# Head zero's preparation in another order: slabs as k, v, q, half of v's projection beside the late tiles of x, products of ones that nothing reads

## The edit

The slabs of head 0 are loaded and multiplied as k, v, q instead of k, q, v, and the second slab is loaded behind the third tile of x. TensorE issues 20 products of ones on ones at the start, which nothing reads. Of v's first half, the products of tile k are issued among the first slab's products for the late tiles (`VALUES_AT`); the second group of b and a products moves behind the sum of squares. VectorE takes two taps of k's convolution ahead of the copy of b and a, q's taps later, `x0` ahead of the scaling of beta and the decays' columns; GpSimd's copy of x's window waits for the last sum of squares. In the startup the decays' products come ahead of k's sums of squares. GpSimd says after each half that gamma times beta is ready, where it said so once. ScalarE's SiLU of q moves behind the window decays.

```diff
-SLABS = [("k", 0), ("q", 0), ("v", 0), ("k", 1)]
+SLABS = [("k", 0), ("v", 0), ("q", 0), ("k", 1)]
 for _h in range(1, HEADS):
...
 PREP_AT = {"level3c": "decay", "level4a": "sumsq_k", "level4c": "decay_win", "level5a": "kk"}
-PREP = ("sumsq_k", "decay", "decay_win", "kk", "sumsq_q")
+PREP_START = ("decay", "sumsq_k", "decay_win", "kk", "sumsq_q")
 TWO_CHAIN_STEPS = ("level3c", "level4c")
...
             for k in range(KT):
-                if k < 2:
-                    slab(k)
+                if k in (0, 3):
+                    slab(k // 3)
                 sp.dma_start(x_in_sb[:, k, :], x_k[k]).then_inc(x_in[k], 16)
...
                 if h:
-                    pool_.wait_ge(S["gamb_done"], h)
+                    pool_.wait_ge(S["gamb_done"], 2 * h)
                 for odd in range(2):
...
                     last = pool_.tensor_tensor(gam[:, c], gam[:, c], beta_m[:, c], ALU.mult)
-                last.then_inc(S["gamb_done"], 1)
+                    if n % 2:
+                        last.then_inc(S["gamb_done"], 1)
                 pool_.wait_ge(S["gwin_exp"], h + 1)
...
             pool_.wait_ge(S["cols_in"], 16)
-            pool_.wait_ge(S["sq_x"], KT)
+            pool_.wait_ge(S["ssum_step"], KT - 1)
             pool_.tensor_tensor(xwn[:, :, :], x_in_sb[:, :, R0:SEQ], bc(cols[:, COL_NORM1:COL_NORM1 + KT], PROJ), ALU.mult)\
...
                     .then_inc(S["x_hi"], 1)
-                if k == 0:
+                if k == 2:
                     act.wait_ge(S["slab_hi_done"], 1)
                     slabs_to(2)
-                else:
+                if k:
                     square(k - 1)
...
             silu_k(0)
-            silu_q(0)
             act.preload_act_table_set(LN_EXP_SET)
-            for step in PREP:
+            for step in PREP_START:
                 prep(0, step)
...
                     slabs_to(5)
+                    silu_q(0)
                     silu_v(0)
...
                         prep(h, "sumsq_q")
-                    elif step in PREP and h + 1 < HEADS:
+                    elif step in PREP_START and h + 1 < HEADS:
                         prep(h + 1, step)
...
             for k in range(KT):
-                if k == 1:
+                if k == 3:
                     first_slab_lo(1)
...
             mean_counts()
-            for gp in range(2):
-                dve.reciprocal(inv_cnt[:, gp, :], inv_cnt[:, gp, :]).then_inc(S["cnt_done"], 1)
+            dve.reciprocal(inv_cnt[:, 0, :], inv_cnt[:, 0, :]).then_inc(S["cnt_done"], 1)
             taken = {}
...
             dve.tensor_tensor(ba_T, bank(6, 2), rstd_row[:, :], ALU.mult).then_inc(S["ba_evac"], 1)
-            evacuate_to(1)
+            evacuate_to(2)
+            conv_taps(dve, 0, "kk", taken)
             dve.wait_ge(S["ba_T_mm"], 1)
...
                .then_inc(S["ba_done"], 1)
-            evacuate_to(2)
             dve.wait_ge(S["ba_done"], 1)
...
                .then_inc(S["sc_dve"], 1)
-            conv_taps(dve, 0, "k", taken)
             dve.wait_ge(S["sc_dve"], 1)
...
             dve.tensor_scalar(sc[:, 1, :, :], sc[:, 1, :, :], 0.0, None, ALU.max).then_inc(S["sc_dve"], 1)
-            evacuate_to(3)
-            conv_taps(dve, 0, "k", taken)
             dve.wait_ge(S["sc_dve"], 10)
...
             dve.tensor_tensor(sc[:, 1, :, :], sc[:, 1, :, :], sc[:, 3, :, :], ALU.add).then_inc(S["sc_dve"], 1)
-            conv_taps(dve, 0, "k", taken)
             dve.wait_ge(S["sc_dve"], 13)
...
                .then_inc(S["g_split"], 1)
-            conv_taps(dve, 0, "qqqq", taken)
+            conv_taps(dve, 0, "k", taken)
             evacuate_to(FIRST + 1)
...
             dve.tensor_scalar(neg_beta[:, :, :], beta[:, :, :], -1.0, None, ALU.mult).then_inc(S["beta_tabs"], 1)
-            conv_taps(dve, 0, "vvv", taken)
+            conv_taps(dve, 0, "qqqqvvv", taken)
             def scale_columns(h):
...
                 elif step == "kk":
-                    dve.wait_ge(S["gamb_done"], h + 1)
+                    dve.wait_ge(S["gamb_done"], 2 * h + 1)
                     lmat = lmats[h % 2]
...
                     dve.wait_ge(S["kk_mm"], 2 * h + 2)
+                    dve.wait_ge(S["gamb_done"], 2 * h + 2)
                     dve.tensor_tensor(gam[:, halfc(1)], bank(PREP_BANKS[1]), gam[:, halfc(1)], ALU.mult)\
...
                         scale_columns(h)
-            for step in PREP:
-                prep(0, step)
-                if step == "sumsq_q":
-                    dve.wait_ge(S["ex_done"], 1)
-                    dve.wait_ge(S["beta_tabs"], 2 + HEADS)
-                    dve.tensor_tensor(beg[:, :, :], beta_in[:, :, :], ex[:, 0, :, :], ALU.mult).then_inc(S["sc_dve"], 1)
-                    dve.wait_ge(S["sc_dve"], 15)
-                    scale_columns(0)
-                evacuate_to(STARTUP_EVAC[step])
-                if step == "decay":
-                    conv_taps(dve, 0, "v", taken)
-                elif step == "decay_win":
-                    for gp in range(2, PG):
-                        dve.reciprocal(inv_cnt[:, gp, :], inv_cnt[:, gp, :]).then_inc(S["cnt_done"], 1)
...
+            for step in PREP_START:
+                prep(0, step)
+                evacuate_to(FIRST + 1)
+                if step == "decay":
+                    conv_taps(dve, 0, "v", taken)
+                elif step == "decay_win":
+                    for gp in range(1, PG):
+                        dve.reciprocal(inv_cnt[:, gp, :], inv_cnt[:, gp, :]).then_inc(S["cnt_done"], 1)
             dve.wait_ge(S["masks_c"], 4 * QUADS)
             x0(0)
+            dve.wait_ge(S["ex_done"], 1)
+            dve.wait_ge(S["beta_tabs"], 2 + HEADS)
+            dve.tensor_tensor(beg[:, :, :], beta_in[:, :, :], ex[:, 0, :, :], ALU.mult).then_inc(S["sc_dve"], 1)
+            dve.wait_ge(S["sc_dve"], 15)
+            scale_columns(0)
             evacuate_to(PASS_END[0])
...
                         mask_diagonals(h)
-                    elif step in PREP and h + 1 < HEADS:
+                    elif step in PREP_START and h + 1 < HEADS:
                         prep(h + 1, step)
...
+            def first_values(k):
+                last = split_product(bank(2), slab_hi[:, 1, blk(k)], slab_lo[:, 1, blk(k)],
+                                     xw_hi[:, k, halfc(0)], xw_lo[:, k, halfc(0)], k == 0, k == KT - 1)
+                if k == KT - 1:
+                    last.then_inc(S["dense_done"], 1)
             def split_product(out_, w_hi, w_lo, a_hi, a_lo, first, final):
...
+            pe.wait_ge(S["mask_done"], 1)
+            for _ in range(WARM_UP):
+                pe.matmul(bank(4)[:, 0:P], ones[:, :], ones[:, :], start=True, stop=True)
             for k in range(KT):
...
                     first_products(k)
-                if k % 4 == 3:
+                if k == 3:
                     ba_products(k)
+                    pe.wait_ge(S["slab_lo_done"], 2)
+                for values in VALUES_AT.get(k, ()):
+                    first_values(values)
             pe.wait_ge(S["ssum_step"], KT - 1)
-            pe.wait_ge(S["mask_done"], 1)
             for half in range(2):
...
             last.then_inc(S["ssum_mm"], 1)
+            ba_products(KT - 1)
+            first_values(KT - 1)
             def small_products(b, left, right):
...
-            at = [INDEX["k", 0, 1] + 1, 0]
+            at = [INDEX["v", 0, 0] + 1, 0]
...
             dense(STARTUP_FIRST, PASS_END[0])
-            for step in PREP:
+            for step in PREP_START:
                 prep(0, step)
...
                         prep(h, "sumsq_q")
-                    elif step in PREP and h + 1 < HEADS:
+                    elif step in PREP_START and h + 1 < HEADS:
                         prep(h + 1, step)
...
-BA_AT, STARTUP_FIRST = 33, 51
-STARTUP_FILL = {"sumsq_k": 14, "decay": 6, "decay_win": 4, "kk": 6, "sumsq_q": 0}
-STARTUP_EVAC = {"sumsq_k": FIRST + 1, "decay": FIRST + 2, "decay_win": FIRST + 2, "kk": FIRST + 2, "sumsq_q": FIRST + 2}
+WARM_UP = 20
+VALUES_AT = {3: (0,), 4: (1, 2), 5: (3, 4), 6: (5,), 7: (6,)}
+BA_AT, STARTUP_FIRST = 16, 52
+STARTUP_FILL = {"decay": 3, "sumsq_k": 4, "decay_win": 2, "kk": 6, "sumsq_q": 0}
```

## The program it belongs to

```python
h = rmsnorm(x, norm1_w)                       # x: (1024, 1024) float32
proj = h @ w_in                               # q, k, v, z of four heads, b, a, pooled channels
qkv = silu(causal_dwconv(proj[:, :1536], conv_w))       # four taps
q = l2norm(q) * 128 ** -0.5; k = l2norm(k)    # heads of 128
beta = sigmoid(b)
g = -exp(a_log) * softplus(a + dt_bias)
# chunks of 64 tokens, per head
G = cumsum(g)
gamma = exp(where(incl, G_i - G_j, -inf))
a_mat = where(strict, (k @ k.T) * beta * gamma, 0) + eye
u, w = triangular_solve(a_mat, [v * beta, k * (beta * exp(G))])
# a scan over the chunks with a 128x128 state gives o
x = x + concat(rmsnorm(o) * silu(z), pooled) @ w_out
h = rmsnorm(x, norm2_w)
x = x + (silu(conv(h @ w_up)_gate) * conv(h @ w_up)_value) @ w_down
return rmsnorm(x, final_norm_w)
```

## Where the time went without the edit

| | |
|---|---|
| time, median of 3 runs | 398.89 us (397.33 to 413.7) |
| profiled execution | 397.99 us, span of the slowest core 396.3 us |
| spans of the eight cores | 390.3 to 396.3 us |
| TensorE matmul busy | 358.4 us, 90% of the span |
| VectorE busy | 243.2 us, 61% |
| ScalarE busy | 180.0 us, 45% |
| GpSimd busy | 153.5 us, 39% |
| TensorE busy from 0 to 10 us | 0.34 us |
| TensorE busy from 60 to 80 us | 14.79 us of 20 |
| chain that ended last, by engine | PE 68%, DVE 15%, DMA 6%, issue 5%, ACT 5% |

### Its profile

One profiled execution on the slowest core, in us unless ns is written; L12 is line 12 of the kernel. 1 busy time (PEld: TensorE's weight loads), 2 busy tenths in 40 slices (PEclk: granted clock), 3 DMA queues, 4 the chain that ended last, 5 costly groups with the idle time before them and its releaser, 6 DMA issues.

```text
span 396.3 us, 9039 instructions; the slowest of 8 cores (390.3 to 396.3 us)
## 1 busy us (share of the span) xinstructions
PE 358.4 (90%) x3666; PEld 309.1 (78%) x3666; DVE 243.2 (61%) x556; ACT 180.0 (45%) x357; POOL 153.5 (39%) x184
## 2 busy tenths in 40 slices
PE   0789998699999998899989989999799999999992
PEld 0556886578878787687888879899699999999991
DVE  7899897684976848949585663425733333333333
ACT  2884248135546344343644516413544444444443
POOL 8518456910891225800044210000444444444440
PEclk9999999699999989999999999999899999999998
DMA  7931100100920012000034212899978999998001
GB/s 214 326 145 56 53 2 1 55 2 6 337 86 2 2 56 105 2 2 4 2 108 147 68 56 56 239 338 330 327 246 308 319 309 320 322 319 310 35 0 53
DMA packets 13033, 56.13 MB, mean 142 GB/s; under 512 B 1728, under 2 KB 3008, under 8 KB 9920
## 3 DMA queue, kind: packets, MB, share of 16 engines
q1 hardware_dynamic: 12704, 55.40, 41.5%
q10 hardware_dynamic: 288, 0.16, 0.4%
HBM read 55.03 MB, written 0.52 MB: 140 GB/s over the span
## 4 chain that ended last, share of the span: by engine, by line
PE 68%; DVE 15%; DMA 6%; issue 5%; ACT 5%; POOL 1%; SPq 0%; DVEq 0%
PE ps L1554 19%; PE ps L1864 18%; PE ps L1458 3%; PE ps L1418 3%; DMA big<-in_w_out 3%; DVE rstd_row L1026 3%; PE ps L1420 3%; PE ps L1419 3%; PE ps L1668 3%; DMA big<-in_xT 2%; PE ps L1565 2%; PE ps L1628 2%; PE ps L1638 1%; PE ps L1510 1%; PE ps L1517 1%
## 5 line engine op out<-in xcount | busy, mean ns | idle before, releaser
L656 POOL TENSOR_TENSOR slab_lo<-ring,slab_hi 128x1024 fp32r<-128x1024 f32 x22 | 51.9, 2358 | 101.0 <-ACT slab_hi L938 101.0
L1864 PEld LDWEIGHTS ps<-kv,ring 128*128 128x128 f32 x672 | 78.9, 191 | 1.9
L1864 PE MATMUL ps<-kv,ring 128*128 128x130 f32 x672 | 79.0, 275 | 0.0
L1383 DVE SCALAR_TENSOR_TENSOR raw<-ps,cols,raw 128x128 f32<-128x128 f32 x84 | 29.4, 351 | 53.1 <-ACT raw L949 51.6
L1554 PE MATMUL ps<-xw_hi,slab_hi 128*128 128x512 f32 (+1 forms) x120 | 49.6, 413 | 0.0
L1554 PE MATMUL ps<-xw_hi,slab_lo 128*128 128x512 f32 (+1 forms) x120 | 48.0, 400 | 0.0
L1554 PE MATMUL ps<-xw_lo,slab_hi 128*128 128x512 f32 (+1 forms) x120 | 47.8, 398 | 0.0
L552 POOL TENSOR_TENSOR gam<-gam,beta_m 128x256 f32<-128x256 f32 x16 | 11.4, 744 | 69.4 <-ACT gam L746 69.4
L949 ACT ACTIVATE raw<-ps,cols 128x128 f32<-128x128 f32 x42 | 19.1, 457 | 33.9 <-PE ps L1864 33.9
L412 DVE SCALAR_TENSOR_TENSOR kv<-raw,cols,kv 128x1023 f32<-128x1023 f32 (+2 forms) x24 | 33.6, 1399 | 0.3
L1554 PE MATMUL ps<-xwn,stage 128*128 128x146 f32 x176 | 26.8, 295 | 0.4 <-DMA stage<-in_w_in 0.4
(11 more groups left out here) (308 smaller groups left out, 731.0 us busy)
## 6 DMA issues: line engine op xcount, KB each, us to landing
ring<-in_w_up SPq DMA_DIRECT2D x22, 1024.0 KB, 7.1
ring<-in_w_down SPq DMA_DIRECT2D x22, 512.0 KB, 8.1
stage<-in_w_in SPq DMA_DIRECT2D x20, 512.0 KB, 3.6
big<-in_xT SPq DMA_DIRECT2D x8, 512.0 KB, 12.2
big<-in_w_out SPq DMA_DIRECT2D x1, 2560.0 KB, 12.9
big<-in_w_out SPq DMA_DIRECT2D x1, 1536.0 KB, 10.3
xwn<-in_xT SPq DMA_DIRECT2D x1, 520.0 KB, 4.3
inverse<-in_final_norm_w SPq DMA_DIRECT2D x1, 512.0 KB, 25.4
```

What stands on the lines that cost most here:

```text
L656: pool_.tensor_tensor(down_lo[:, g % 2, :], ring_down(g), down_hi[:, g % 2, :].bitcast(F32), ALU.subtract)\
L1383: dve.scalar_tensor_tensor(y, up[:, LEAD - tap:WIN - tap], cols[:, c + LEAD - tap:c + LEAD - tap + 1], y, ALU.mult, ALU.add)\
L1864: last = pe.matmul(bank(up_bank(g, e))[:, 0:WIN], ring_up(g)[:, e, k, :], h2[:, k, :] if g else x2_w[k], start=(k == 0), stop=(k == KT - 1))
```

## Forecast, written ahead of the run

Head 0's preparation, not TensorE, was taken as the limit where the change acts. Terms 2.2 + 1 - 1.3 + 2.5 = 4.4 us took 398.9 to 394.5 us, with a range from 389.5 to 399.

## On the chip

The kernel now needs 2.0% more time.

The changed kernel took 406.16 us (median of 6 runs, 405.28 to 416.75) and the kernel before 398.69 us (median of 6 on the same chip): a ratio of 1.0203, 95% interval 1.0167 to 1.0238. It is slower, by about 2%; whether by a little less or more than 2% the interval leaves open. The ratio is taken over the fast runs, without the one slow run that each kernel had (413.70 and 416.75 us), and so is not the quotient of the two medians.

What follows compares the result with a forecast made beforehand.

Steps and rivals of the forecast that it cites:

- The limit in this stretch: Head 0's preparation, not TensorE, limits: TensorE idles 5.22 us before the first solver operands, and is full from about 80 us.
- The scaling behind `x0`: VectorE's scaling of beta and the decay columns, ahead of `x0` before, leaves the path by coming behind it: 2.2 us gained.
- Earlier decay products and the signal per half: Head 0's preparation: earlier decay products and a signal per half of gamma may give about 1 us more.
- The late split: ScalarE's split of k's second slab waits for v's second half, delaying the decays' right sides about 1 us; costs about 1.3 us.
- The clock: Shorter TensorE idle time keeps its clock up: 1.5 us back on eight dense products, about 1 us on transposes before them.
- The unread products at the start: The extra products on ones lie in time in which TensorE waits for loads and cost nothing.
- The way to the other side: Late split delays right sides over 3 us, TensorE idles twice at low clock: 402 us; slower by over 2% given 0.05.

Runs made afterwards that it cites:

- both parts put back: Changed kernel with k's sums of squares ahead of the decays' products again and own buffers for k's second slab: ratio 1.0042 to the kernel before.

## Review

### Why the prediction was wrong

**The main cause.** In the changed startup the decays' products stand ahead of k's sums of squares on TensorE, although what they read is ready last. TensorE stands idle for 2.4 to 4.0 us for it, the sums that were ready wait behind, and so do the exponentials that need them; the clock falls to 1.2 GHz for part of the 12 us that follow, on all eight cores, and this work, which the first solver step waits for, is done at it. With these two steps put back in their old order, and nothing else, the kernel went from 1.0203 to 1.0046 of the time before (intervals 1.0167 to 1.0238 and 1.0026 to 1.0065, on different chips); with k's second slab given buffers of its own as well, it stood at 1.0042 where the changed kernel on the same chip stood at 1.0228. The low clock alone is the smaller part: held at 1.00 through this stretch by unread products, with the order left as changed, the kernel still took 1.013 of the time before, and with the order put back it took 1.0046 although a core was at the low clock for as long as in the changed kernel on the mean, 8.5 us between 45 and 90 us.

**The limit in this stretch: right.** I took head 0's preparation for the limit. In the four runs that brought the first solver step 2.7 to 6.0 us sooner than in the changed kernel the MLP started 1.6 to 5.6 us sooner. What I took for granted behind it, that TensorE is full from about 80 us on and the rest follows, held only in part: with both parts put back the first solver step comes 2.6 us sooner behind the norm than in the kernel before, and yet the MLP starts 2.7 us later (278.3 us for 275.6, on different chips).

**The scaling behind `x0`, 2.2 us to be gained: right by itself, but given back.** From the end of L to the first solver step the changed kernel needs 4.7 us (74.73 to 79.45) where the kernel before needed 6.8 (65.92 to 72.70). But the copies of k's next projection out of PSUM now stand behind that scaling, and TensorE waits 2.1 us for them after the first solver step. With the copies put ahead, that wait went and others took its place; the MLP started no sooner, 282.8 us in both.

**Earlier decay products and the signal per half, 1 us to be gained: the step that failed.** I counted the new order as a gain. The exponentials need the decays' products and the sums of squares, so the gain depends on which of the two is ready last. It is the right sides, and with the sums behind them the exponentials came 31.2 us behind the norm's products where they had come at 27.2; with the sums put ahead of them again, and nothing else, they came at 28.8. So the new order cost 2.4 us where I had put it down as a gain. The signal per half gave nothing that the trace shows: in the changed kernel VectorE waited for k times k on TensorE (4.8 us on the slowest core), not for GpSimd.

**The late split, 1.3 us against: undersized.** The mechanism was there: ScalarE waited 7.95 us, until 45.45 us, for v's second half, and with it the exponentials for beta and g. The right sides ended 3.2 us later on the slowest core (58.81 for 55.61), 2.4 us later behind the norm on the mean, where I had put 1. Of the 2.4 us, 1.6 are there when VectorE hands over g, 52.57 us for 50.18 on the slowest cores, whose norm's products began at 33.32 and 32.48; the other 0.8 come on GpSimd, whose first right side took 2.02 us beside a tap of VectorE's convolution where it took 1.04. GpSimd's low part and masks in turn now fall on VectorE's small steps for g, and this I had left out: the steps took 5.7 us (46.88 to 52.57), hardly less than the 6.2 of before (44.00 to 50.18), though the taps of the convolution that stood between them are gone. Timeline of VectorE in the changed kernel, core 4:

```profile
49.94 0.97 DVE L1116 TENSOR_TENSOR sc<-sc 128x32 f32<-128x32 f32 x1
50.94 0.96 DVE L1119 TENSOR_TENSOR sc<-sc 128x32 f32<-128x32 f32 x1
```

and in the kernel before, core 1:

```profile
48.03 0.19 DVE L1119 TENSOR_TENSOR sc<-sc 128x32 f32<-128x32 f32 x1
```

The same operation took 0.97 us beside GpSimd's masks (49.81 to 51.85 us) and 0.19 us with GpSimd idle. The Trainium skill, "SBUF — State Buffer", section "SBUF: two separate sides", says that VectorE with two SBUF inputs and a GpSimd operation that reads SBUF take turns on one pair of ports, the later one blocked for the whole instruction of the other; the trace agrees, 0.97 us beside GpSimd and 0.19 alone.

**The clock, 2.5 us to be gained: the wrong sign.** I expected one shorter idle time and a clock that stays up. There were more idle times, and the clock fell earlier, and on the slowest core for 20.5 us of 45 to 90 us where it had been 6.8 (on the mean of the cores 8.5 for 6.4): there k's sums of squares took 3.40 us for 1.84, k times k 3.75 for 2.02. With 23 unread products in the two idle times the granted clock stood at 1.00 from 54 to 72 us on every core, and the first solver step came 2.7 us sooner behind the norm. The Trainium skill, "TensorE: Matmul & The Clock Gate", section "What's actually happening", has an idle TensorE at 1.2 GHz and a busy one at 2.4 GHz; the trace of the changed kernel agrees, eight dense products at 0.46 us each behind an idle time (3.67 us for the eight from 83.46 us on) and others at 0.23 us each (twelve that start between 53.27 and 55.85 us). An idle time is not the only thing that it fell behind: with both parts put back it fell on a core that had waited for 0.56 us.

**The unread products at the start cost nothing: not shown wrong.** They ran from 1.19 to 7.77 us, ahead of the first product on x at 9.96 us. They did not keep the clock up either: on core 4 the granted clock was 0.50 from 12 to 18 us. In the kernel before the products there came 0.43 us apart as well, until 17.7 us on core 1. No run took them out.

**What I did not count: the norm.** 21 of v's 24 moved products stand ahead of the norm's sum on TensorE, and its products started 1.6 us later on the mean (34.5 for 32.9 us), though VectorE had the sum sooner, at 30.96 us for 32.42 on the slowest cores. In the kernel before TensorE waited 0.7 us for VectorE's sum on every core; in the changed kernel it came to the sum out of its products with no wait, on every core, so here its own work was the limit. The 5.6 us of work that was moved is no gain while the preparation is the limit.

**The way to the other side** that I named, a late split with two idle times at the low clock and 402 us, is close to what happened; it came with 406.2 us. That it was worse than I had feared goes with the sums of squares standing behind the second of them; I had named the late split for it, not the order.

**What stays open.** Of the 7.2 us by which the MLP starts later, 2.2 lie in the passes over the heads behind 84 us, where the instructions are in the same order. On core 3, which has a granted clock of 1.00 in both kernels from 88 to 276 us, the stretch from the second solver step to the MLP is the same, 195.8 us before and 195.9 after. On core 2 it went from 195.1 to 199.8 us. Busy time and clock there, core 2, the kernel before:

```profile
130.00:170.00 40.00, 38.52 (x484) 1.00 0.13 41
170.00:210.00 40.00, 38.19 (x551) 1.00 0.17 54
```

and the changed kernel:

```profile
130.00:170.00 40.00, 36.53 (x476) 0.96 0.11 41
170.00:210.00 40.00, 39.01 (x502) 0.96 0.08 28
```

From 170 to 210 us six of the eight cores of the changed kernel dip, none of before. Over the whole of the passes, from the second solver step to the MLP, TensorE was at the low clock for 4.3 us on the mean of the cores, for 1.7 before, and idle for 8.3 us, for 7.3 before. At half the clock 2.6 us more cost about 1.3 us (an estimate), and with 1.0 us more of idle time that is about the 2.2. Core 0 shows the idle part: it has no dip there, where the kernel before has one, and yet took 197.2 us for 195.8, with 3.1 us more of idle time. With both parts put back TensorE was at the low clock for 6.7 us of the passes and idle for 7.7, and they took 199.7 us where they had taken 196.4; its second solver step comes at 78.6 us, ahead of the 79.2 us of before, so what is left of the loss there, 1.0042, lies behind it. Why the clock dips more often in the passes was not tried and stays open.

### What to carry to other kernels

Where an engine takes its work in order, put the step whose input is ready last behind the ready ones that the same consumer needs; an early place in the queue does not make a late input come sooner. Before a buffer's order is changed, look at who waits for its release and what stands behind that wait in the same queue: here one conversion held back the exponentials, the masks and the right sides. Work moved into waiting time gains only if the freed time is on the path; otherwise TensorE runs dry sooner, and here the work behind the idle time was done at half the clock. And compare the cores, not only their mean: the time is that of the slowest, and a wait ahead of work that the path needs made them spread.

### What the runs showed of the hardware

- The granted clock fell on cores whose TensorE had hardly waited. With both parts put back, core 4 had no wait of over 0.6 us from the norm's products to the first solver operands, and yet 0.80 from 54 to 60 us and 0.63 from 60 to 66. The low level began at 57.6 us, behind a wait of 0.56 us, 16 matmuls of one column (1.95 us) and four dense ones. The kernel before has the same small matmuls, between dense ones and with no wait, at 1.00.
- Cores of one run differ. In the changed kernel core 4 stood at 0.50 for the whole of 60 to 72 us and core 2 at 0.72, with the same program and the same waits within 1.3 us, and the slowest core sets the time.
- Two of the three chips grant less in the MLP. Busy time and clock of core 4 from 300 to 350 us on the second chip (idle times filled), PE, PEld, DVE, ACT, POOL, clock, DMA share, GB/s:

```profile
300.00:350.00 50.00, 50.00 (x324) 47.65 (x324) 17.21 (x52) 20.58 (x44) 19.41 (x9) 0.81 0.78 269
```

On the first chip the kernel before has 384 matmuls in the same 50 us, at 1.00. The kernel before takes 412.8 us there for 398.7, which is why the ratios above are each of one chip. It was not profiled there, but the mean granted clock of its cores is on record, 0.92 to 0.95 where the first chip has 0.98 to 0.99.
